# A split of 16 down panels into 384, 384 and 288 columns in a two-layer encoder step

## The edit

The units of the down panels whose weights are rows 1024 to 2047 of mlp_down (the second group, eight panels in each of the two MLPs) take columns 0 to 383, 384 to 767 and 768 to 1055. Their matmuls, their bank, their reads of h and their addition to f follow. The first of them waits for two tiles of the last up panel's h ahead of its last chunk, and each evacuation waits for all three tiles of f of the group before. All other units, the up panels that write h among them, stay at 352 columns.

```diff
+        def wide(n):
+            return UNITS[n].kind == "dn" and LOADS[UNITS[n].load].row == D
+        def span(n):
+            t = UNITS[n].t
+            return ((0, 384), (384, 384), (768, TOK - 768))[t] if wide(n) else (t * TT, TT)
         def bank(n):
-            return ps[:, n % NB, 0:TT]
+            return ps[:, n % NB, 0:span(n)[1]]
+        def columns(buf, c, n):
+            c0, w = span(n)
+            return buf[:, c * TOK + c0:c * TOK + c0 + w]
...
-                    hi, lo = pt(src[0], k, t), pt(src[1], k, t)
+                    hi, lo = columns(src[0], k, n), columns(src[1], k, n)
...
                     if i == KC - 1:
-                        pe.wait_ge(h_ready, done - 2 + t)
+                        pe.wait_ge(h_ready, done - 2 + (min(t + 1, 2) if wide(n) else t))
...
                 if u.kind in ("dn", "dn3"):
-                    dve.wait_ge(evac_d, evac_no[n - 48] + 1)
-                    ins = nc.vector.tensor_tensor(pt(f, m, t), bank(n), pt(f, m, t), ALU.add)
+                    dve.wait_ge(evac_d, evac_no[n - 48 - t + 2] + 1)
+                    ins = nc.vector.tensor_tensor(columns(f, m, n), bank(n), columns(f, m, n), ALU.add)
```

## What the kernel has to compute

```python
D_MODEL = 1024
D_FF = 4 * D_MODEL
...
        hn = rmsnorm(x, p['norm_ffn_pre'][l])
        f = jnp.square(jax.nn.relu(hn @ p['mlp_up'][l])) @ p['mlp_down'][l]
        x = x + rmsnorm(f, p['norm_ffn_post'][l])
```

## Where the time went without the edit

| what | value |
|---|---|
| time, median of 3 | 2213.76 us (2212.97 to 2214.03) |
| the profiled execution's own time | 2213.8 us |
| its span | 2212.0 us |
| PE busy | 2191.2 us (99%), 13833 matmuls |
| PEld (weight loads) busy | 2177.7 us (98%) |
| DVE busy | 885.8 us (40%) |
| ACT busy | 674.5 us (30%) |
| granted TensorE clock, mean | 0.997 |
| chain that ended last | PE 96%, ACT 2%, DVE 1%, issue 1% |

### Its profile

One profiled execution on the slowest core, in us unless ns is written; L12 is line 12 of the kernel. 1 busy time (PEld: TensorE's weight loads), 2 busy tenths in 40 slices (PEclk: granted clock), 3 DMA queues, 4 the chain that ended last, 5 costly groups with the idle time before them and its releaser, 6 DMA issues.

```text
span 2212.0 us, 32219 instructions
## 1 busy us (share of the span) xinstructions
PE 2191.2 (99%) x13833; PEld 2177.7 (98%) x13833; DVE 885.8 (40%) x1389; ACT 674.5 (30%) x1158; POOL 93.0 (4%) x108
## 2 busy tenths in 40 slices
PE   9999999999999999999999999999999999999998
PEld 8889999999999999999999999999999999999998
DVE  5666347322322332333853333374223223322335
ACT  6564345301311320233521112454113103202333
POOL 1000000000000000000032332000000000000000
PEclk9999999999999999999999999999999999999999
DMA  6111422111111111132311114121111111111132
GB/s 216 48 39 30 136 76 79 49 48 48 46 41 48 48 48 48 44 100 79 101 56 48 48 48 134 58 91 48 48 49 48 48 47 41 48 48 48 58 117 79
DMA packets 228893, 143.02 MB, mean 65 GB/s; under 512 B 5248, under 2 KB 227408, under 8 KB 228752
## 3 DMA queue, kind: packets, MB, share of 16 engines
q1 hardware_dynamic: 228304, 140.89, 21.0%
q0 software_dynamic: 416, 0.07, 0.0%
q10 hardware_dynamic: 32, 0.01, 0.0%
HBM read 119.22 MB, written 21.73 MB: 64 GB/s over the span
## 4 chain that ended last, share of the span: by engine, by line
PE 96%; ACT 2%; DVE 1%; issue 1%; DMA 0%; DVEq 0%; ACTq 0%
PE ps L669 31%; PE ps L670 31%; PE ps L672 31%; PE ps L757 1%; PE ps L713 1%; PE ps L729 0%; PE ps L785 0%; PE ps L722 0%; ACT v_junk L1162 0%; PE ps L679 0%; ACT w_all L911 0%; DMA w_all_raw<-in_w_in_even_dram 0%; ACT L1124 0%; ACT L1177 0%; ACT L1133 0%
## 5 line engine op out<-in xcount | busy, mean ns | idle before, releaser
L669 PE MATMUL ps<-x_hi,w_all 128*128 128x352 f32 x2328 | 761.0, 327 | 2.5 <-DVE x_lo L1383 2.5
L670 PE MATMUL ps<-x_lo,w_all 128*128 128x352 f32 x2328 | 747.7, 321 | 0.0
L672 PE MATMUL ps<-x_hi,w_all 128*128 128x352 f32 x2304 | 739.6, 321 | 0.0
L669 PE MATMUL ps<-h_hi,w_all 128*128 128x352 f32 x1728 | 559.3, 324 | 0.0
L672 PE MATMUL ps<-h_hi,w_all 128*128 128x352 f32 x1728 | 554.2, 321 | 0.0
L670 PE MATMUL ps<-h_lo,w_all 128*128 128x352 f32 x1728 | 554.1, 321 | 0.0
L669 PEld LDWEIGHTS ps<-x_hi,w_all 128*128 128x128 f32 x2328 | 437.6, 188 | 5.6 <-issue 2.9
L670 PEld LDWEIGHTS ps<-x_lo,w_all 128*128 128x128 f32 x2328 | 438.8, 188 | 2.2
L672 PEld LDWEIGHTS ps<-x_hi,w_all 128*128 128x128 f32 x2304 | 432.3, 188 | 0.0
L911 ACT CAST w_all<-w_all_raw 128x1024 fp32r<-128x1024 f32 x168 | 175.9, 1047 | 518.5 <-DMA w_all_raw<-in_mlp_down_dram 319.7
L670 PEld LDWEIGHTS ps<-h_lo,w_all 128*128 128x128 f32 x1728 | 324.8, 188 | 0.0
(11 more groups left out here) (218 smaller groups left out, 1480.2 us busy)
## 6 DMA issues: line engine op xcount, KB each, us to landing
w_all_raw<-in_mlp_up_dram SPq DMA_DIRECT2D x60, 512.0 KB, 4.0
w_all_raw<-in_mlp_down_dram SPq DMA_DIRECT2D x60, 512.0 KB, 4.2
x_save<-f SPq DMA_DIRECT2D x12, 1408.0 KB, 6.3
x_old<-x_save SPq DMA_DIRECT2D x12, 1408.0 KB, 11.3
w_all_raw<-in_c_w_in_dram SPq DMA_DIRECT2D x22, 512.0 KB, 3.8
w_all_raw<-in_w_in_even_dram SPq DMA_DIRECT2D x15, 512.0 KB, 4.0
x_rows<-in_x_prompt_dram SPq DMA_DIRECT2D x8, 512.0 KB, 7.8
w_all_raw<-in_w_out_even_dram SPq DMA_DIRECT2D x6, 512.0 KB, 4.3
```

The lines of the kernel that those rows point to most:

```text
L669: nc.tensor.matmul(dst, wh, hi, start=(i == 0), stop=False)
L670: nc.tensor.matmul(dst, wh, lo, start=False, stop=False)
L672: last = nc.tensor.matmul(dst, wl, hi, start=False, stop=(i == KC - 1))
```

## Expected

The prediction took the MLPs as bound by TensorE's gapless matmuls. With matmul and column counts kept, 172, 172 and 132 ns make 3 times 158.9 and the waits cost nothing, so it forecast 2214.2 us, between 2212.2 and 2219.

## On the chip

The edit hardly moved the run time (+0.15%).

| what | before | after |
|---|---|---|
| time, median of 20 runs each | 2213.78 us (2211.68 to 2216.22) | 2216.82 us (2215.03 to 2219.18) |
| ratio, 95% interval | | 1.0015 (1.0008 to 1.0021) |
| span of the profiled execution | 2212.0 us | 2214.2 us |

What follows compares the result with a forecast made beforehand.

Steps and rivals of the forecast that it cites:

- no term of its sum: Whole kernel: no term of the predicted sum was expected above 1 us, with half a microsecond left for something small.
- The step that failed: Changed down panels: a matmul costs its columns at 2.4 GHz and a fixed 12 ns: 172, 172 and 132 ns, sum unchanged.
- The alternative that the prediction named: Changed down panels: what comes on top of each matmul is in proportion to its columns, which also leaves the sum unchanged.
- The rival of a floor: 288-column matmuls: fp32r weight load sets a floor near 158.9 ns, losing up to 10.2 us, 2224 us; slower overall had 0.19.
- matmuls of 128 columns: Not fp32r, each with its own load, 110 ns: a floor there would lie under the 132 ns that 288 columns want.
- the new wait for a second tile of h: First down unit: costs nothing; h is there about 1.1 us after the up panel, the wait stands 3.6 us in.
- VectorE's additions to f: Changed down panels: additions of 0.52 us become 0.57, 0.57 and 0.43 us, behind units of 3.2 us and more.

## Review

### Why the prediction was right in its verdict and wrong in one step

The change made the kernel 3.0 us slower (2213.78 to 2216.82 us, ratio 1.0015, 1.0008 to 1.0021). The prediction had 2214.2 us, 2212.2 to 2219, and 0.74 on a change of at most 0.2%. The time lies in the range, and the verdict held; but the prediction said that no term of its sum would be above 1 us, and the widths cost 3.1 us. That both held is luck in part: the upper end of 2219 us came from no term of the sum, and a loss twice as large would have passed the 0.2%, which are 4.4 us.

**The cause.** TensorE runs without a gap in the MLPs, so the time is the sum of the distances between the starts of its matmuls. In the changed panels a matmul of 384 columns takes 175.6 ns and one of 288 columns 133.0 ns, where one of 352 takes 159.0 ns: a panel of 24 matmuls of each unit takes 11.620 us instead of 11.447 us. 16 panels make 2.8 us; another 0.34 us are lost at the edges, nearly all of it in the first units of 352 columns behind each changed stretch, which take up to 3.88 us instead of 3.82 before they are at their old pace. The later waits cost nothing (below). With the same split in 32 panels instead of 16, each stretch of eight cost the same 1.57 us, and the kernel took 2221.99 us, 1.0034 (1.0022 to 1.0045) of the kernel before.

**The step that failed: that a matmul costs its columns at 2.4 GHz and a fixed 12 ns.** From the one width in the trace, 352 columns at 158.9 ns, the prediction took 12 ns as a constant and got 172, 172 and 132 ns, with the old sum.

What comes on top is no constant: with two widths in a panel it was 11.2 ns at 256 columns, 12.2 at 320, 12.3 at 352 (in the kernel before), 15.5 at 360, 15.4 to 15.6 at 384, 16.0 at 448 and 19.1 at 512. That it grows would not by itself make the change slower: a price on a straight line over the width leaves the sum of three units as it is. The loss comes from where the widths lie about such a line. Drawn through 256 and 512 columns (117.8 and 232.4 ns), it has 160.8 ns at 352 columns, 175.1 at 384 and 132.1 at 288. The 352 columns of the kernel before took 159.0, 1.8 ns less; the 384 of the change took 0.5 and the 288 took 0.9 ns more. By this estimate, some three quarters of the 173 ns a panel are a low price that was given up, and one quarter is what the new widths cost above the line. In the other splits 350, 354, 356 and 360 columns took 159.8 to 165.6 ns, between 1.1 ns below the line and 1.9 ns above it. All 17 splits of 1056 that were measured cost more than three times 352, by 80 ns (368-368-320, and 348-356-352) to about 200 ns (350-350-356, and 360-360-336) a panel. The alternative that the prediction named, an amount in proportion to the columns, would also have left the sum as it was, and was wrong by the same numbers.

The Trainium skill, in "TensorE: Matmul & The Clock Gate", section "Back-to-back issue gap", gives the gap of a matmul by itself as its columns over 2.4 GHz and a fixed 2.5 ns, and says of a stream of weight loads and matmuls that the distance is set by both. By the fixed term the change would be worth nothing, and the traces do not agree: they have 11 to 19 ns on top, growing with the width. In the trace every matmul has a load of its own, 13833 of either; that both share in the distance fits this, but no run took the loads away, so it is not shown.

**The rival of a floor.** The prediction's way to the slower side was a floor near 159 ns under the matmuls of 288 columns, worth 10 us. There is none: they take 133 ns, and 256 columns take 118. The prediction reasoned from matmuls of 128 columns, which start 110 ns apart, that no floor lies above 132 ns, and that was right.

**The waits.** The prediction put the new wait for a second tile of h (the activations that the up panels write) at nothing, since h is there 1.1 us after the up panel and is wanted 3.6 us in. Right: in the trace of the kernel before VectorE had that tile ready 1.2 us after the up panel, and with the later waits kept and all units at 352 columns, a stretch of eight down panels took 91.574 us against 91.573, and the kernel 1.000 (0.999 to 1.001) of the time before. VectorE's additions to f, put at 0.57 and 0.43 us, were near that: they took 0.56 us at 384 columns and 0.46 at 288, behind units of 4.2 and 3.2 us, and nothing waited for them.

**Place and mixture.** Neither is the main cause. In the orders 288-384-384 and 384-288-384 a panel took 11.607 us, 13 ns less than in the order of the change. With nothing but 384 columns in the panels around it, a matmul of 384 took 174.8 ns, and with nothing but 288, one of 288 took 133.3. Both shift a price by some ns, though: the middle unit of panels with nothing but 384 columns took 173.5 ns and those beside it 175.4 and 175.5, and the same unit of 352 columns took 159.0 ns in some surroundings and 161 to 162 in others.

What remains open is what makes the price of a width, why 352 columns among equals lie 1.8 ns under the line and the other widths up to 2 ns on either side of it, and what carries the state from one unit to the next. No run moved a unit of unchanged width to other columns or banks with the rest as it was, so that the alignment of the first column, above all of 350, 354 and 356 columns, is not excluded as a part of it. In the change the distances repeat to a nanosecond from panel to panel while VectorE, ScalarE and the transfers do different things beside them, which speaks against contention and for something inside TensorE's own stream; in the split 350-350-356 two sums take turns, 11624 and 11656 ns. This is argued from the repetition and was not tested.

### What to carry to other kernels

Where TensorE is the bound, do not take a matmul's price at another width from one width and a formula: the width in use may be a cheap one. 2 ns on each of thousands is microseconds, and here 350-350-356, 2 to 4 columns off the old widths, cost more than the split 32 and 64 columns off. Read the price from the starts in a trace; one launch whose panels take many widths gives the whole table, good to 1 or 2 ns for another surrounding, where timing would need many rounds. Number the matmuls of two traces from the first on and subtract the starts of those with the same number: it tells in which units a tenth of a per cent went, and keeps out what differs at the start of the kernel from run to run.

### What the runs showed of the hardware

- At a granted clock of 1.00, back-to-back fp32r matmuls of 128 by 128 weights, each with a load of its own, started 117.8 ns apart at 256 columns, 159.0 at 352, 175.6 at 384 and 232.4 at 512. On top of the columns at 2.4 GHz that is 11 to 19 ns. The mean of every width measured between 256 and 512 columns lay within about 2 ns of the line through these ends, 0.448 ns a column and 3.2 ns (an estimate from the two ends). The Trainium skill's section "Back-to-back issue gap" in "TensorE: Matmul & The Clock Gate" has about 131 ns for 512 columns in a sustained stream; for this type, the measurement is 232 ns, more than the 213 ns of the columns at full clock.
- The distances inside a unit differ in a pattern. At 352 columns six matmuls, two input chunks, go 161, 155, 159, 161, 162, 156 ns and repeat within 1 ns; at 288 columns, alone, they go from 131 to 135.
- A unit's price depends on what ran before it. Behind 288 columns, the units of 352 took 3873, 3876, 3848 and 3840 ns before they took 3813 to 3819 again; behind 336 and 348 columns only the first took more, 3840; behind 344, 368 and 400 columns they were at 3807 to 3819 at once.
